# Another order of evictions, splits and rank counting around the router of a two-layer trunk

### What is the reference?

```python
def trunk(x, mem, ...):                      # x (1, 256, 1024), mem (1, 256, 1024), float32
    h = x
    for i in range(2):
        proj = rmsnorm(h, norm_mix[i]) @ w_in[i]
        y_ssd, y_sb = ssd_branch(...), stick_breaking_attention(...)
        merged = sigmoid(g_ssd) * (y_ssd @ w_ssd_o[i]) + sigmoid(g_sb) * (y_sb @ w_sb_o[i])
        h = h + merged @ w_out[i]
        h = h + cross_attention(rmsnorm(h, norm_xa[i]), rmsnorm(mem, norm_mem[i]), wq, wk, wv, wo)
        u = rmsnorm(h, norm_ffn[i])
        h = h + (swiglu(u, ...) if i == 0 else moe_ffn(u, ...))
    return rmsnorm(h, final_norm)

def cross_attention(h, mem_n, wq, wk, wv, wo):       # 4 heads of 128 over 256 memory tokens
    s = (h @ wq) . (mem_n @ wk) per head * 128 ** -0.5
    return (softmax(s) . (mem_n @ wv)) @ wo

def swiglu(u, w_gate, w_up, w_down):                 # 1024 -> 2816 -> 1024
    return (silu(u @ w_gate) * (u @ w_up)) @ w_down

def moe_ffn(u, w_router, w_gate, w_up, w_down):      # 8 experts, the best 2 of each token
    logits = u @ w_router
    top_val, top_idx = top_k(logits, 2)
    combine = sum over the 2 of one_hot(top_idx, 8) * softmax(top_val)
    return sum over e of combine[:, e] * swiglu(u, w_gate[e], w_up[e], w_down[e])
```

### What was edited?

On TensorE the rank and count matmuls come after two more steps of `every_token(1)`; the second chunk's first half of gate and up waits for two of the four evictions of the gather, its second half for all four; the transposes of the slots (`slots_of(0)`) move from the first down product to the second. On ScalarE and VectorE the halves of `u` are evicted ahead of `tokens_hi` and `tokens_lo`, and ScalarE's split of unit MOE0 + 2 goes behind them; the splits of units 3 and 4 of the experts, the exponential, the router's weights and the visit count change places. VectorE's split of the second `xo` unit moves ahead of the softmax of heads 2 and 3, in both layers.

```diff
--- before.py
+++ after.py
@@ -797,18 +797,16 @@
             made[0] = MOE0 + 2
             act.wait_ge(turned, 4 * i)
             square(0)
-            tokens_hi(0)
             half_hi(0, 0)
             square(1)
             half_hi(0, 1)
-            feed(MOE0 + 2)
+            tokens_hi(0)
             half_hi(1, 0)
             half_hi(1, 1)
             tokens_hi(1)
+            feed(MOE0 + 2)
             act.wait_ge(logitT_ps, 1)
             act.activation(by_expert, ps[0:2 * NE, 6, 0:S], ACT.Copy).then_inc(logitT_out, 1)
-            act.wait_ge(r_mask, 1)
-            act.activation(rt1[:, 4, :], rt1[:, 3, :], ACT.Exp).then_inc(r_exp, 1)
 
 
             def gathered(count, b, bank):
@@ -856,22 +854,25 @@
 
                 if first:
 
+                    split_e(3)
+                    act.wait_ge(r_mask, 1)
+                    act.activation(rt1[:, 4, :], rt1[:, 3, :], ACT.Exp).then_inc(r_exp, 1)
                     act.activation(silu_one[:, :], one[:, 0:1], ACT.Silu)
                     act.wait_ge(g0_ps, 1)
                     act.activation(act0[:, 0, :], ps[:, 0, 0:256], ACT.Silu).then_inc(g0_silu, 1)
-                    split_e(3)
                     act.wait_ge(unit_used, MOE0 + 2)
                     act.activation(act0[:, 1, :], ps[:, 1, 0:256], ACT.Silu).then_inc(e_silu, 1)
+                    gathered(1, 0, FIRST_BANKS[0])
                     act.wait_ge(e_act, 1)
                     act.activation(act0_hi[:, :, :], act0[:, :, :], ACT.Copy).then_inc(g0_hi, 1)
-                    for b in range(4):
+                    for b in range(1, 4):
                         gathered(b + 1, b, FIRST_BANKS[b])
+                    split_e(4)
                     hT_out(0)
-                    split_e(4)
                 for c in range(1 if first else 0, CH2):
                     if c:
                         split_e(3 * c + 2)
-                    if c == 1:
+                    if c == (2 if first else 1):
                         slots_out(at(2, 1))
                     if c == CH + 2:
                         slots_out(at(2, 2))
@@ -1225,6 +1226,7 @@
                 feed(UNIT_OF[l, "xo", 0])
                 softmax_divide(0)
                 softmax_divide(1)
+                feed(UNIT_OF[l, "xo", 1])
                 for a in range(2, XH):
                     softmax_max(a)
                 for a in range(2, XH):
@@ -1302,11 +1304,11 @@
             tokens(0)
             add_xo(1, 1)
             half_lo(0, 0)
-            tokens_lo(0)
             tokens(1)
             half_lo(0, 1)
             half_lo(1, 0)
             half_lo(1, 1)
+            tokens_lo(0)
             tokens_lo(1)
             for v in (rank2, mask2):
                 link(dve.memset(v[:, :, 2 * NE:], 0.0))
@@ -1351,9 +1353,18 @@
             link(dve.tensor_copy(rank2[:, :, 0:NE], ps[:, 7, 0:16].rearrange("p (t e) -> p t e", t=NT)))
             select(lambda v: slice(v, v + 1))
 
+            def visit_count():
+
+                dve.wait_ge(r_count, 1)
+                link(dve.tensor_reduce(visits[:, 0:1], ps[:, 5, 0:NE], AX.X, ALU.max))
+                link(dve.tensor_scalar(visits[:, 1:2], visits[:, 0:1], 128.5, float(NE // 2), ALU.is_gt, ALU.mult))
+                link(dve.tensor_scalar(visits[:, 2:3], visits[:, 1:2], float(NE // 2 - 1), None, ALU.add))
+                dve.tensor_copy(visits_i[:, :], visits[:, 2:3]).then_inc(r_done, 1)
+
             def weights():
 
                 dve.wait_ge(r_exp, 1)
+                link(dve.tensor_scalar(rank2[:, :, NE:2 * NE], rank2[:, :, 0:NE], -128.0, None, ALU.add))
                 link(dve.tensor_scalar(rt1[:, 5, :], rt1[:, 4, :], 1.0, None, ALU.add))
                 link(dve.reciprocal(rt1[:, 6, :], rt1[:, 5, :]))
                 link(dve.tensor_tensor(out=rt1[:, 7, :], in0=rt1[:, 4, :], in1=rt1[:, 6, :], op=ALU.mult))
@@ -1362,13 +1373,6 @@
                 for i in range(2):
                     dve.tensor_tensor(out=comb2[:, :, NE * i:NE * i + NE], in0=one0, in1=one1,
                                       op=ALU.add).then_inc(r_twice, 1)
-                dve.wait_ge(r_twice, 4)
-                dve.wait_ge(r_count, 1)
-                link(dve.tensor_scalar(rank2[:, :, NE:2 * NE], rank2[:, :, 0:NE], -128.0, None, ALU.add))
-                link(dve.tensor_reduce(visits[:, 0:1], ps[:, 5, 0:NE], AX.X, ALU.max))
-                link(dve.tensor_scalar(visits[:, 1:2], visits[:, 0:1], 128.5, float(NE // 2), ALU.is_gt, ALU.mult))
-                link(dve.tensor_scalar(visits[:, 2:3], visits[:, 1:2], float(NE // 2 - 1), None, ALU.add))
-                dve.tensor_copy(visits_i[:, :], visits[:, 2:3]).then_inc(r_done, 1)
 
             def gathered(count, b, bank):
 
@@ -1414,20 +1418,22 @@
 
                 if first:
 
+                    split_e(3)
                     dve.wait_ge(g0_silu, 1)
                     dve.tensor_tensor(out=act0[:, 0, :], in0=act0[:, 0, :], in1=ps[:, 0, 256:512], op=ALU.mult)
-                    weights()
                     dve.wait_ge(e_silu, 1)
                     dve.tensor_tensor(out=act0[:, 1, :], in0=act0[:, 1, :], in1=ps[:, 1, 256:512],
                                       op=ALU.mult).then_inc(e_act, 1)
+                    gathered(1, 0, FIRST_BANKS[0])
                     dve.wait_ge(g0_hi, 1)
                     dve.tensor_tensor(out=act0_lo[:, :, :], in0=act0[:, :, :], in1=act0_hi[:, :, :].bitcast(F32),
                                       op=ALU.subtract).then_inc(g0_lo, 1)
-                    for b in range(4):
+                    for b in range(1, 4):
                         gathered(b + 1, b, FIRST_BANKS[b])
-                    split_e(3)
+                    visit_count()
+                    weights()
+                    split_e(4)
                     hT_out(0)
-                    split_e(4)
                 for c in range(1 if first else 0, CH2):
                     if c:
                         split_e(3 * c + 2)
@@ -1934,6 +1940,7 @@
             ins.then_inc(r_ps, 1)
             every_token(0, range(7, 8)).then_inc(g0_ps, 1)
             every_token(1, range(4)).then_inc(unit_used, 1)
+            every_token(1, range(4, 6))
             pe.wait_ge(r_mask, 1)
             mask = rt[:, 6]
             pe.matmul(ps[:, 7, 0:NE], tri_lt[:, :], mask[:, 0, :], start=True, stop=True)
@@ -1941,7 +1948,7 @@
             pe.matmul(ps[:, 7, NE:2 * NE], one[:, :], mask[:, 0, :], start=False, stop=True).then_inc(r_rank, 1)
             pe.matmul(ps[:, 5, 0:NE], one[:, :], mask[:, 0, :], start=True, stop=False)
             pe.matmul(ps[:, 5, 0:NE], one[:, :], mask[:, 1, :], start=False, stop=True).then_inc(r_count, 1)
-            every_token(1, range(4, 8)).then_inc(unit_used, 1)
+            every_token(1, range(6, 8)).then_inc(unit_used, 1)
 
 
             def gather(half, banks):
@@ -2039,7 +2046,7 @@
                 def slots_of(v):
 
                     if first and v == 0:
-                        pe.wait_ge(r_done, 1)
+                        pe.wait_ge(r_twice, 4)
                     else:
                         pe.wait_ge(e_add, at(8, 4 * v + 1))
                     for t in range(NT):
@@ -2060,8 +2067,8 @@
 
                 if first:
                     pe.wait_ge(e_act, 1)
-                    pe.wait_ge(ue_lo_out, 4)
-                    steps(0, 0, 0, before_down=lambda: slots_of(0), turn=turn_every_token, start=True)
+                    pe.wait_ge(ue_lo_out, 2)
+                    steps(0, 0, 0, before_up=lambda: pe.wait_ge(ue_lo_out, 4), turn=turn_every_token, start=True)
                 else:
                     pe.wait_ge(ue_lo_out, at(4, 2))
                     gate_up_e(0, MOE0, 0, 0, 0, 0, False)
@@ -2070,7 +2077,7 @@
                     scatter_first(0)
                     steps(0, 0, 0, before_up=lambda: scatter_rest(0), before_down=lambda: slots_of(0),
                           turn=lambda: turn_e(0, 0), start=True)
-                steps(0, 1, 0)
+                steps(0, 1, 0, before_down=(lambda: slots_of(0)) if first else None)
                 with pe.Fori(1, CH // 2) as i:
                     steps(i, 0, 0)
                     steps(i, 1, 0)
@@ -2087,6 +2094,7 @@
                 down_e(CH2 - 1, MOE0 + EU2 - 1, 2, 1, False, True)
 
             pair(0, True)
+            pe.wait_ge(r_done, 1)
             n_more = pe.value_load(visits_i[0:1, 0:1], min_val=NE // 2 - 1, max_val=NE - 1)
             with pe.Fori(0, n_more) as m:
                 pair(m, False)
```

### What does the profiler show before the change?

The page is one execution under the profiler, slowest core; times in us unless marked ns, Lnnn a source line. Parts: engine busy times, 40 slices in busy tenths (PEclk is TensorE's granted clock), DMA queues, the critical chain, the costliest instruction groups (busy, mean ns, idle before and its releaser), DMA issues.

```text
span 1595.6 us, 24337 instructions
## 1 busy us (share of the span) xinstructions
PE 1558.8 (98%) x9120; PEld 1364.7 (86%) x9120; DVE 1214.2 (76%) x1097; ACT 1012.4 (63%) x1011; POOL 80.2 (5%) x80
## 2 busy tenths in 40 slices
PE   8999999999998999999999999999999999999997
PEld 7899999799998899999778888888888888888885
DVE  5596775645445497675788998989989899898997
ACT  5773645544445674645567777777777777777775
POOL 3021100000000112100000000000000000000000
PEclk9999999999999999999999999999999999999998
DMA  7334454355553334456469999899989999899993
GB/s 270 133 125 175 176 190 154 134 185 184 185 185 131 132 133 159 185 187 236 159 235 375 363 362 350 340 374 358 368 326 348 374 353 372 314 352 371 356 372 127
DMA packets 57245, 407.14 MB, mean 255 GB/s; under 512 B 6848, under 2 KB 6976, under 8 KB 8272
## 3 DMA queue, kind: packets, MB, share of 16 engines
q1 hardware_dynamic: 56304, 402.92, 67.3%
q0 software_dynamic: 864, 3.21, 0.6%
HBM read 405.06 MB, written 1.05 MB: 255 GB/s over the span
## 4 chain that ended last, share of the span: by engine, by line
PE 89%; DVE 4%; ACT 4%; issue 2%; POOL 0%; DMA 0%; DVEq 0%; ACTq 0%; POOLq 0%
PE ps L1491 27%; PE ps L1493 27%; PE ps L1492 27%; PE ps L2002 1%; ACT whi L842 1%; DVE wlo L1405 1%; PE ps L1558 1%; PE ps L1719 1%; DVE wlo L924 1%; ACT whi L491 0%; PE ps L1574 0%; PE ps L1635 0%; PE ps L1955 0%; PE ps L1954 0%; PE ps L1781 0%
## 5 line engine op out<-in xcount | busy, mean ns | idle before, releaser
L1405 DVE TENSOR_TENSOR wlo<-raw_e,whi 128x2048 fp32r<-128x2048 f32 x264 | 604.3, 2291 | 76.4 <-ACT whi L842 68.5
L842 ACT ACTIVATE whi<-raw_e 128x2048 fp32r (+1 forms) x264 | 504.9, 1914 | 52.4 <-PE ps L1493 39.0
L924 DVE TENSOR_TENSOR wlo<-raw,whi 128x2048 fp32r<-128x2048 f32 x114 | 271.3, 2386 | 126.1 <-ACT whi L491 125.8
L491 ACT ACTIVATE whi<-raw 128x2048 fp32r<-128x2048 f32 x114 | 218.0, 1915 | 111.7 <-PE ps L1493 110.8
L1491 PE MATMUL ps<-whi,xn_r 128*128 128x512 f32 x696 | 278.4, 400 | 1.8 <-issue 1.5
L1493 PE MATMUL ps<-wlo,xn_r 128*128 128x512 f32 x696 | 272.2, 391 | 0.0
L1491 PE MATMUL ps<-u_hi,whi 128*128 128x256 f32 x944 | 270.2, 286 | 1.8 <-DVE u_lo L960 1.3
L1492 PE MATMUL ps<-whi,o_both 128*128 128x512 f32 x696 | 271.3, 390 | 0.0
L1492 PE MATMUL ps<-u_hi,wlo 128*128 128x256 f32 x944 | 267.4, 283 | 0.0
L1493 PE MATMUL ps<-u_lo,whi 128*128 128x256 f32 x944 | 267.3, 283 | 0.0
L1491 PEld LDWEIGHTS ps<-u_hi,whi 128*128 128x128 f32 x944 | 181.3, 192 | 8.0 <-issue 5.4
(11 more groups left out here) (319 smaller groups left out, 2037.0 us busy)
## 6 DMA issues: line engine op xcount, KB each, us to landing
raw_e<-units SPq DMA_DIRECT2D x267, 1024.0 KB, 5.7
raw<-units SPq DMA_DIRECT2D x115, 1024.0 KB, 4.8
xtok<-mem POOLq DMA_DIRECT2D x2, 1024.0 KB, 5.3
h<-x SPq DMA_DIRECT2D x2, 512.0 KB, 3.9
out<-xn SPq DMA_DIRECT2D x2, 512.0 KB, 2.6
xc<-ffn_row POOLq DMA_DIRECT2D x1, 512.0 KB, 4.3
xc<-final_row POOLq DMA_DIRECT2D x1, 512.0 KB, 4.9
wdt<-w_dt SPq DMA_DIRECT2D x1, 64.0 KB, 3.9
```

What stands on the lines that cost most here:

```text
L491: act.activation(whi[:, u % HL, :], raw_at(u), ACT.Copy).then_inc(hi_made, 1)
L842: act.activation(whi[:, (MOE0 + j) % HL, :], raw_e[:, bass.ds(slots[j % RAW_E], 1), :], ACT.Copy).then_inc(hi_made, 1)
L924: dve.tensor_tensor(out=wlo[:, u % HL, :], in0=raw_at(u), in1=whi[:, u % HL, :].bitcast(F32), op=ALU.subtract).then_inc(lo_made, 1)
L1405: dve.tensor_tensor(out=wlo[:, (MOE0 + j) % HL, :], in0=raw_e[:, bass.ds(slots[j % RAW_E], 1), :], in1=whi[:, (MOE0 + j) % HL, :].bitcast( ...
```

### What were the times without the change?

| what | value |
|---|---|
| median of 3 runs | 1598.98 us (1597.94 to 1600.86) |
| profiled execution | 1597.5 us, span 1595.6 us |
| TensorE matmul busy (PE) | 1558.8 us, 98% |
| weight loads (PEld) | 1364.7 us, 86% |
| VectorE (DVE) | 1214.2 us, 76% |
| ScalarE (ACT) | 1012.4 us, 63% |
| DMA | 407.14 MB, mean 255 GB/s |
| chain that ended last | PE 89%, DVE 4%, ACT 4%, issue 2% |
| granted TensorE clock | 0.995 of full speed over the span |

### Did it help?

Change in run time: -0.29%.

| | before | after |
|---|---|---|
| median, range, 7 runs each | 1598.98 us (1597.94 to 1600.86) | 1594.64 us (1592.88 to 1595.71) |
| ratio to before, 95% interval | | 0.9971 (0.9962 to 0.998) |
| profiled execution, span | 1597.5 us, 1595.6 us | 1592.88 us, 1591.1 us |
| PE busy, DVE busy, ACT busy | 1558.8, 1214.2, 1012.4 us | 1558.2, 1213.8, 1012.6 us |
| granted TensorE clock | 0.995 | 0.995 |

The account below looks back on a forecast made before the run. Behind the router TensorE was taken as the bound, busy 174.70 of 175 us. Saving 1.9 us up to the down product and 0.8 us at xo gave 2.7 us: 1598.98 to 1596.3 us, between 1594.3 and 1598.6.

Parts of the forecast that it names:

- Within 0.2%: Whole kernel: the time changes by no more than 0.2% either way; chance 0.58.
- The second chunk and its first down product: Behind the gather: down begins at 810.5 instead of 813.2 us, slot transposes still to come; 1.9 us saved.
- The xo split: VectorE's split of the second xo unit fits into 2.95 us idle, removing TensorE's 0.4 us wait per layer; 0.8 us.
- The later router: At the router: logits move from 792.06 to about 793.3 us, but TensorE has 1.4 us more work first; costs nothing.
- about 1.7 us in small gaps: Between 780 and 816 us: the part of TensorE's roughly 4.4 us of standing that lies in small gaps.
- The second chunk: Behind the gather: waiting for two evictions lets it begin at about 804.0 instead of 804.8 us.
- The first down product: After the second chunk: begins at 810.5 instead of 813.2 us, with the 0.75 us slot transposes moved behind it.
- The wait for the low part of unit 4: Before the first down product: TensorE's 1.2 us; the unit's split, at 810.9 us before, ends near 809.9.
- The strongest way to slower: VectorE's reordered queue, 798 to 812 us, comes 2 us late at masks and again at down product: 1600.3 us.

### Why was the prediction right in direction and held the time, but fell short?

**Direction and main mechanism: right.** The prediction said that behind the router TensorE is the bound, so idle time taken from it reaches the end. It does: a lead of 5.1 us at 845 us of the span is still 4.5 us at the end, and with nothing but the second xo unit's split moved up the kernel took 1597.15 us (ratio 0.9989 to the kernel before, which took 1599.64 us on that chip), with nothing but this move missing 1595.89 us (0.9979 to 1598.93 us).

**Size: too small.** Forecast 2.7 us and 1596.3 us, measured 4.3 us and 1594.64 us, inside the range of 1594.3 to 1598.6. "Within 0.2%" was given the largest chance, and the ratio of 0.9971 lies beyond it. Three terms of the sum were too small. The earlier split of the second xo unit was put at 0.8 us for both layers and gave 1.45 us. The later rank matmuls were put at nothing; their stretch gave 0.7 us. The second chunk and its first down product were put at 1.9 us and gave 2.27 us. Together the trace has 4.4 us. The sizes were taken from idle rows ("Between 780 and 816 us it stands for about 4.4 us", "the 0.4 us that TensorE waited"), and these show less than a stall costs. A matmul's row is 0.39 us long while matmuls start every 0.23 us, so each stall hides 0.16 us under the row before it, and the restart costs 0.1 us or more. The Trainium skill has both numbers in "TensorE: Matmul & The Clock Gate", sections "Single matmul latency" and "Back-to-back issue gap": for a single bf16 matmul at 2.4 GHz a latency of (398 + N) / 2.4, 379 ns for 512 columns, and, for matmuls alone, a gap of N / 2.4 + 2.5, 216 ns. This trace agrees nearly, with 390 ns rows and starts 228 ns apart. For a stream in which every matmul has its weight load, as here, the second section gives about 131 ns at 512 columns; the 228 ns of this trace differ from that, and the measurement decides.

**The xo split, forecast 0.4 us in each layer: 0.7 us.** The split fitted into VectorE's idle time as said. The stall cost 0.54 us between starts and some more in restarts; moved alone, the split took 0.73 and 0.74 us off the two stretches.

**The later router, "costs nothing": its stretch gained 0.7 us.** This step failed: the prediction weighed what the move could cost and put what it could gain at nothing. It had "about 1.7 us in small gaps" of TensorE. The largest, 1.07 us for the low part of u, stays with the change; but 0.39 us of them were TensorE standing for the router's mask ahead of the ranks, which the move takes away:

```profile
794.61 0.39 PE L1493 MATMUL ps<-wlo,u_hi 128*128 128x512 f32 x1
795.38 0.39 PE L1939 MATMUL ps<-rt,tri_lt 128*128 128x8 f32 x2 [0.39 <-DVE rt L1345]
```

The starts are 0.77 us apart. With the change they are 0.33 us apart, and TensorE comes to the ranks just when the mask is ready:

```profile
793.55 0.39 PE L1499 MATMUL ps<-up_lo,u_hi 128*128 128x512 f32 x1
793.88 0.39 PE L1946 MATMUL ps<-rt,tri_lt 128*128 128x8 f32 x2
```

VectorE read the logits 0.6 us later, counted from the router's first transposes, where 1.2 us had been forecast, and the 1.4 us of work in front of the ranks covered it. The reordered evictions of u beside it are worth 0.1 us in that stretch: with them alone put back it took 18.18 us in place of 18.10 (18.80 before the change), and the kernel 1595.0 us, ratio 0.9975. With the ranks alone put back TensorE waited 1.3 us for the mask and the kernel took 1595.74 us, ratio 0.9976; by the trace 0.5 us of that were left behind the first down product.

**The second chunk, forecast to start 0.8 us earlier: 0.8 us from the gather on,** and 3.7 us in all with what was gained ahead of it. With the wait for all four evictions put back it started 1.2 us later.

**The first down product, forecast at 810.5 us: 807.6 us.** The forecast moment left out what is gained ahead of the router, and that was 2.1 us (1.45 us by the xo split, 0.7 us by chance: a different start and falls of the clock in other places); the other 0.7 us are those of the ranks. The wait for the low part of unit 4 went as forecast, because ScalarE now makes its high part ahead of `hT_hi`, at 801.02 us in place of 808.93; its idle row was 1.20 us, its removal gave 1.2 us between starts and 0.2 us in the product behind it.

**The strongest way to slower,** a VectorE queue that comes late at the masks and at the down product, did not come. TensorE met the ranks with 0.1 us between the starts beyond the usual, and the down product without a wait. It could be brought about: with the splits of units 3 and 4 put back, so that VectorE made that of unit 3 behind the evictions, the visit count and the router's weights, TensorE stood 1.90 us for it, the clock fell behind that wait, and the kernel took 1598.21 us (ratio 0.999), 3.0 us more than with the change by the ratios.

**The main cause** of the measured 4.3 us: five stalls of TensorE on VectorE's and ScalarE's program order are gone or shorter. By the starts in the timelines they gave 0.74 and 0.71 us (xo unit, two layers), 0.7 us (ranks and evictions of u), 0.83 us (two evictions in place of four) and 1.4 us (split of unit 4), 4.4 us together. For the first four, runs that made or undid a piece alone bear this out in their traces; for the 1.4 us of unit 4 there is no such run, only the timelines of before and after. Open is how much the two-of-four wait is worth on average: putting four back cost 1.2 us of waiting, 2.7 us in an execution where the clock fell as well, and 1.9 us by the ratios to the kernel before, with an interval of about 1.5 us on each ratio.

### What carries over to other kernels?

Take a stall of TensorE as the distance between the starts of two matmuls minus the usual distance, not as the idle row: here a row of 0.38 us of idle time cost 0.7 us, and a handful of small stalls made up 0.3% of the kernel. Look in VectorE's timeline for idle time that ends in a wait for TensorE, and put there what TensorE will need next; a 2.28 us split in a hole of 2.95 us was free. A late result is free if TensorE's own work is put in front of it, and a loss in one place can be got back at the next wait (with the ranks put back early, 1.38 us at the gather and 0.53 us behind the first down product), so count to the point where the engines meet again. Look at what an operation now stands behind, too: 2.0 us of small operations of VectorE in front of one split came with a wait of TensorE for it of 2.07 us by the starts.

### What did the runs show of the hardware that was not expected?

A wait of TensorE of 1.82 or 1.90 us, in an otherwise busy stretch, was followed by a fall of the granted clock to 0.50 (1.2 GHz): it came 1.0 us and 0.5 us after work began again, and the twelve products that take 2.8 us at full clock took 4.4 us. Waits of 1.46 and 1.20 us in the kernel before stood in stretches with a granted clock of 1.00. The length of a wait does not decide it alone: in the kernel before, a wait of 2.13 us near 490 us of the span was followed by a granted clock of 1.00 up to 504 us. Products of 512 columns started every 0.43 us at the lower clock and every 0.228 us at the full one. The Trainium skill, "TensorE: Matmul & The Clock Gate", section "Wait — 56ns, not 53.3ns?", has 426.7 ns at 1.2 GHz and 215.7 ns at 2.4 GHz; the first agrees, the second is 12 ns below what these products with their alternating weight loads show. The rows get longer too, 0.63 for 0.39 us.

The place of such falls differs between executions of nearly the same work. Between 296 and 310 us the mean granted clock was 0.88 in the kernel before, 1.00 in the changed one and 0.76 in the one that waits for four evictions, and the last two run the same instructions there. From 488 to 504 us it was 1.00, 0.89 and 0.79. That moves a single profile by up to 3 us before the router, so parts of one microsecond were read here from stretches that begin and end close to what was changed.
